# Input projection summed over features in four rounds beside the modulation blocks, and split products for the first block's other projections, on one Trainium2 core

## Chip, core and metric
One core of one Trainium2 chip runs the whole program. Its engines are PE (TensorE: matmuls, with PEld for the weight loads), DVE (VectorE), ACT (ScalarE), POOL (GpSimd) and SP (SyncE, which here only issues the loads of the weight stream). The metric is device microseconds of one execution, the median over the runs.

## What is computed
Two transformer blocks over 256 tokens of width 1024. All that the change touches lies in the first block, up to the peer queries:

```
ada = c @ w_ada + b_ada                       # shift1, scale1, gate1, shift2, scale2, gate2
h = rms_norm(x, g_norm1) * (1 + scale1) + shift1
z = h @ w_in                                  # 1024 x 3524: q, k, v, index q/k/w, pool, gates
q, k, ik = rms_norm of their parts
y_attn = dsa_attention(q, k, v, iq, ik, iw) @ w_up_attn     # keys chosen by index scores
y_pool = pool_mixer(zp, w_pool_grp, s_pool) @ w_up_pool
g_attn, g_pool = split(sigmoid(zg))
x = x + gate1 * ((g_attn * y_attn + g_pool * y_pool) @ w_out)
h2 = rms_norm(x, g_norm2) * (1 + scale2) + shift2
x = x + gate2 * peer_ffn(h2, ...)             # begins with h2 @ w_peer_q
```
The second block (a recurrent branch, a sparse attention and a feed-forward part) follows and isn't touched, apart from the numbers of the buffers that it uses.

## The kernel before
All large weights come as one stream of quarters of 128 x 1024 floats (512 KB) in an order that `plan()` writes out: four modulation blocks ada0 to ada3, the seven 512-column blocks of the input projection in0 to in6, up_pool, ada9, ada4, up_attn, out0, out1, pq0, pq1, and then the expert tables and the second block. Blocks in `PAIRED` stand in turn with a partner, a quarter of one and a quarter of the other: in1 with ada6, in6 with ada7, up_pool with ada8, out0 with ada5, out1 with ada10, pq1 with ada11. SP loads the quarters strictly in this order into a ring of four slots; it loads a slot again once its quarter has left it.

What a quarter does in its slot depends on `SPLIT`. A split quarter is rounded by ACT to fp32r (`high`, L977), POOL subtracts that from the quarter (`low`, L2071), and the slot is then free; PE multiplies the two halves with the two halves of the activation (`hTh`, `hTl`) in three matmuls (`product`, L344 to L346). `high` and `low` have four buffers each, numbered like the ring's slots, and ACT may round into one only after PE has finished with it. A plain quarter is read from the ring by PE as fp32 in one product (L342: up_pool, up_attn, out0, out1), or by DVE, which accumulates a modulation block weighted by c: per quarter two instructions, the first of a block L1558, the others L1560; PE then sums the block over the partitions with one-column matmuls (L513).

Each engine follows an order that is written out by hand, with semaphores between them. At the start PE turns the normalised x (L483) and sums ada0 to ada3. DVE makes scale and shift of all 1024 features (L1579, L1580), applies them chunk by chunk (L1443) to the turned x, ACT rounds the result to `hTh` (L1018), DVE subtracts (`hTl`, L1456). PE then multiplies in0, in1 and in2 one after the other, block by block, each into two of the PSUM banks 4 to 7. Then PE turns the index queries and keys (L655), multiplies in3, makes the index products (L668), multiplies in4, makes the pool means (L677), and multiplies in5 and in6. ACT copies each block to `Z` (L1083) and rounds quarters ahead of PE between its other duties (`ahead`). DVE accumulates ada6 right behind the making of hT, then normalises keys and queries (L1595), forms the index scores (L1620, L1622), chooses 64 keys by eight rounds of maximum and replacement (L1630 on), and accumulates ada7 and ada8. In the first attention (`attention("a1")`, eight units) each unit passes PE, DVE (maximum L1493), ACT (exponential L1046), DVE (row scaling L1508), PE (turning L608), ACT and DVE (copies L1055, L1515) and PE (values L624); DVE also accumulates a quarter of ada9 or ada4 in each. Behind it PE multiplies up_attn, turns the gated mix, sums ada6 to ada9, multiplies out0 and the first half of out1, sums ada4 and ada5 for gate1 (L508, L509), and multiplies the rest of out1; DVE accumulates ada5 and ada10 meanwhile and adds to x (L1694, L1695).

Of the kernel before, what the change touches and what calls it, by code (L numbers as in the profile page):

```python
# [87 lines left out]
PAIRED = {"in1": "ada6", "in6": "ada7", "up_pool": "ada8", "out0": "ada5", "out1": "ada10",  # L88
# [3 lines left out]
def plan():  # L92

    order = [f"ada{j}" for j in range(4)]
    for name in [f"in{i}" for i in range(Z1B)] + ["up_pool", "ada9", "ada4", "up_attn", "out0", "out1", "pq0", "pq1"]:
        order += [name] + [PAIRED[n] for n in [name] if n in PAIRED]
# [27 lines left out]
SPLIT = [NAME_AT[b].rstrip("0123456789") in ("in", "pq", "u", "v", "rx", "ry", "z", "ro", "ao", "oo", "fg", "fv",  # L124
                                                "dn") for b in range(N_QUARTERS)]


def nth_split(b):

    return sum(SPLIT[i] for i in range(b % RING, b + 1, RING))  # L130


def build_program(nc, a, out):
    ctx = ExitStack()
    with ctx:
# [84 lines left out]
        OT1 = take(4, S)  # L220
        late_acc = take(ADA_B - 4, NB)
        y_pool = XN1
        M1, MT1 = N1, NT1
# [98 lines left out]
        def wait_used(eng, name, q=QUARTERS - 1):  # L322
            b = quarter_no(name, q)
            if SPLIT[b]:
                eng.wait_ge(multiplied[b % RING], nth_split(b))
# [10 lines left out]
        def parts(b):  # L336
            return Pair((high[:, b % RING, :], low[:, b % RING, :]))
# [11 lines left out]

        TURNS = ("n1", "m1", "n2", "n3", "q2", "c2", "k2", "pz", "m2", "n4")  # L350
# [5 lines left out]
        KEPT = {"m1": KC, "q2": KC, "k2": KC, "c2": 2 * KC, "pz": KC}  # L356
# [14 lines left out]


# [32 lines left out]
        def free_slot(name, q, ins):  # L405
            b = quarter_no(name, q)
            ins.then_inc((multiplied if SPLIT[b] else left)[b % RING], 1)
# [71 lines left out]
        def _(pe):  # L479
# [24 lines left out]
            def ada(j):  # L504
# [6 lines left out]
                else:  # L511
                    for q in range(4):
                        last = pe.matmul(PS[:, 7, 4 * j + q:4 * j + q + 1], src[:, q * P:(q + 1) * P], ones[:, 0:1],  # L513
# [9 lines left out]
            def token_major(name, src, bank, per=2, rows=P, first=True, last=True, inner=NB, c0=0, norm=None,  # L523
                            bank_done=None, quarters=range(QUARTERS), mixed=False):


                for h in quarters[:-2] if bank_done else quarters:
# [3 lines left out]
                    if mixed:  # L531
                        pe.wait_ge(sem("mixed_split"), h + 1)
# [111 lines left out]
            def z1(i):  # L644
                if i >= 2:
                    pe.wait_ge(sem("z_kept"), 2 * (i - 1))
                token_major(f"in{i}", hT, lambda t, o, i=i: 4 + (2 * i + t) % 4, norm="n1" if i == 0 else None)

            for i in range(3):
                z1(i)  # L650
# [7 lines left out]

            turned1(5, Z)
# [3 lines left out]
            z1(3)  # L663
# [30 lines left out]
            token_major("up_pool", poolT, lambda t, o: 4 + (2 + 2 * t + o) % 4, per=1, inner=D)  # L694
# [4 lines left out]
            pe.wait_ge(sem("attn1_kept"), 2)  # L699
            token_major("up_attn", OT1, lambda t, o: 4 + 2 * t + o, per=1, inner=D, bank_done="up_done")  # L700
# [4 lines left out]
            pe.wait_ge(sem("turned_kept"), kept_by("m1", KC))  # L705

            def out1(*quarters, done=None):
                token_major("out1", MT1, lambda t, o: 5 + 2 * t, quarters=quarters, bank_done=done)

            token_major("out0", MT1, lambda t, o: 4 + 2 * t)  # L710
# [24 lines left out]
            def peer_u(m, r=0):  # L735
# [9 lines left out]
                last.then_inc(multiplied[b % RING], 1)  # L745
# [34 lines left out]
            def peer_v(m, r=0, first=False):  # L780
# [10 lines left out]
                last.then_inc(multiplied[b % RING], 1)  # L791
# [17 lines left out]
            for t in range(T):  # L809
                for half in range(2):  # L810
                    for m in pair:
# [4 lines left out]
                        if t and half:  # L816
                            last.then_inc(multiplied[b % RING], 1)
# [120 lines left out]
            for half in range(2):  # L938
                token_major(f"oo{half}", hT, lambda t, o, half=half: 4 + 2 * t + half, mixed=(half == 0),
# [21 lines left out]
        def _(act):  # L961
# [10 lines left out]
            def round_quarter(b, r=0):  # L972

                act.wait_ge(loaded[b % RING], 16 * (b // RING + 1) + 16 * r)
                if nth_split(b) > 1:
                    act.wait_ge(multiplied[b % RING], nth_split(b) - 1 + r)
# [1267 lines left out]
```

## Time and profile before

| | us |
|---|---|
| median of 3 runs (lowest, highest) | 1657.17 (1652.24, 1659.60) |
| profiled execution | 1656.26 |
| its span, first to last instruction | 1654.4 |
| PE busy | 1556.4 (94%) |
| POOL busy | 1103.9 (67%) |
| DVE busy | 1101.6 (67%) |
| ACT busy | 840.4 (51%) |

The profile is of one execution. Busy time counts an engine's instructions, not its waits. A row of the order of time gives the start in us, the duration, the engine, the line, what it writes and reads, the count of instructions merged into the row, and in brackets the idle time ahead of it with what ended it. PE's durations overlap, since matmuls are pipelined; the distance of two starts is the time that one costs.

### The profile page before, as it was taken

How to read it: one execution, taken by the hardware profiler on the slowest of the kernel's cores; microseconds unless marked ns; L12 is line 12 of the kernel's file. 1: busy time of each engine (PE TensorE's matmuls, PEld its weight loads, DVE VectorE, ACT ScalarE, POOL GpSimd, SP SyncE). 2: the span in 40 equal slices, each digit the busy share in tenths (PEclk: the TensorE clock that was granted, in tenths of full speed). 3: DMA queues.
4: the chain of work that ended last, by engine and by line, in shares of the span. 5: the costliest groups of instructions: out<-in, count | busy, mean ns of one | idle time of the engine just before them, and what ended most of it. 6: DMA issues, size and time to landing. Idle time of an engine off the chain costs nothing. (4 is left out here: it accounts for less than half of the span.)

```text
span 1654.4 us, 27016 instructions
## 1 busy us (share of the span) xinstructions
PE 1556.4 (94%) x9679; PEld 1359.3 (82%) x9679; DVE 1101.6 (67%) x1666; ACT 840.4 (51%) x1437; POOL 1103.9 (67%) x453
## 2 busy tenths in 40 slices
PE   2898898999999999999999999999999988999999
PEld 2685537999999999988888888888888756799987
DVE  5563645999937777768888888761756275368850
ACT  1454215555566666655445554547764354554443
POOL 0771006889986666658888888855985621688896
PEclk9999789999999999999999999999999889999999
DMA  7665355455454444435555555545554510455554
GB/s 278 207 230 203 127 181 201 165 178 178 153 190 141 140 141 141 141 127 190 190 194 193 196 190 191 198 141 176 192 192 140 166 52 26 153 179 182 187 179 140
DMA packets 77397, 280.07 MB, mean 169 GB/s; under 512 B 8577, under 2 KB 9089, under 8 KB 77186
## 3 DMA queue, kind: packets, MB, share of 16 engines
q1 hardware_dynamic: 76592, 276.68, 49.3%
q10 hardware_dynamic: 722, 2.27, 0.4%
q8 instruction: 55, 0.90, 0.2%
q14 instruction: 28, 0.23, 0.1%
HBM read 277.86 MB, written 1.05 MB: 169 GB/s over the span
## 5 line engine op out<-in xcount | busy, mean ns | idle before, releaser
L2071 POOL TENSOR_TENSOR low<-ring,high 128x1024 fp32r<-128x1024 f32 x449 | 1103.7, 2470 | 539.9 <-ACT high L977 539.3
L977 ACT ACTIVATE high<-ring 128x1024 fp32r<-128x1024 f32 x449 | 472.8, 1058 | 438.1 <-PE PS L346 381.7
L344 PE MATMUL PS<-hTh,high 128*128 128x256 f32 (+1 forms) x1648 | 472.7, 287 | 9.7 <-POOL low L2071 7.5
L346 PE MATMUL PS<-hTh,low 128*128 128x256 f32 (+1 forms) x1648 | 467.9, 284 | 0.0
L345 PE MATMUL PS<-hTl,high 128*128 128x256 f32 (+1 forms) x1648 | 467.8, 284 | 0.0
L344 PE MATMUL PS<-high,hTh 128*128 128x512 f32 x940 | 370.6, 394 | 14.4 <-POOL low L2071 5.9
L345 PE MATMUL PS<-low,hTh 128*128 128x512 f32 x940 | 367.9, 391 | 0.0
L346 PE MATMUL PS<-high,hTl 128*128 128x512 f32 x940 | 367.8, 391 | 0.0
L1801 DVE TENSOR_TENSOR hTl<-region,hTh 128x256 fp32r<-128x256 f32 x128 | 289.2, 2261 | 57.9 <-ACT hTh L1231 57.9
L344 PEld LDWEIGHTS PS<-hTh,high 128*128 128x128 f32 (+1 forms) x1648 | 316.3, 192 | 13.0 <-POOL low L2071 9.2
L345 PEld LDWEIGHTS PS<-hTl,high 128*128 128x128 f32 (+1 forms) x1648 | 316.2, 192 | 0.0
L346 PEld LDWEIGHTS PS<-hTh,low 128*128 128x128 f32 (+1 forms) x1648 | 315.8, 192 | 0.0
L344 PEld LDWEIGHTS PS<-high,hTh 128*128 128x128 f32 x940 | 177.9, 189 | 54.4 <-issue 10.4
L346 PEld LDWEIGHTS PS<-high,hTl 128*128 128x128 f32 x940 | 177.7, 189 | 37.3
L345 PEld LDWEIGHTS PS<-low,hTh 128*128 128x128 f32 x940 | 178.1, 189 | 36.4
L1204 ACT ACTIVATE onehot<-gate,gate_rest 128x128 fp32r<-128x128 f32 x256 | 82.1, 391 | 66.8 <-DVE gate L1763 66.8
L1560 DVE SCALAR_TENSOR_TENSOR region<-ring,cols,region 128x512 f32<-128x512 f32 x84 | 75.3, 897 | 49.6 <-DMA ring<-in_stream 46.5
L1774 DVE TENSOR_TENSOR region<-region,PS 128x256 f32<-128x256 f32 (+31 forms) x64 | 35.3, 551 | 61.6 <-PE PS L771 61.6
L342 PE MATMUL PS<-ring,region 128*128 128x512 f32 x128 | 63.5, 654 | 3.0 <-ACT region L1083 1.2
L771 PE MATMUL PS<-onehot 128*128 128x128 f32 x256 | 60.7, 276 | 0.0
L342 PEld LDWEIGHTS PS<-ring,region 128*128 128x128 f32 x128 | 26.1, 210 | 38.8 <-issue 31.5
L770 PE MATMUL PS<-onehot 128*128 128x128 f32 x256 | 57.1, 261 | 0.7 <-ACT onehot L1204 0.7
(283 smaller groups left out, 1535.1 us busy)
## 6 DMA issues: line engine op xcount, KB each, us to landing
ring<-in_stream SPq DMA_DIRECT2D x523, 512.0 KB, 3.3
X<-in_x SPq DMA_DIRECT2D x1, 1024.0 KB, 5.1
region<-in_band ACTq DMA_DIRECT2D x1, 1024.0 KB
result<-X SPq DMA_DIRECT2D x4, 256.0 KB, 2.0
region<-in_skeys ACTq DMA_DIRECT2D x1, 512.0 KB
region<-in_consts ACTq DMA_DIRECT2D x1, 352.0 KB, 3.4
region<-in_wpool ACTq DMA_DIRECT2D x1, 256.0 KB
cols<-in_cols SPq DMA_DIRECT2D x1, 208.0 KB, 5.1
```

Of the source, the lines that this page charges most:

```text
L342: return pe.matmul(out_, stat, mov, start=start, stop=stop, **kw)
L344: pe.matmul(out_, sh, mh, start=start, stop=False, **kw)
L345: pe.matmul(out_, sh, ml, start=False, stop=False, **kw)
L346: return pe.matmul(out_, sl, mh, start=False, stop=stop, **kw)
L770: pe.matmul(dst, rows[:, j, :], high_[:, j, :], start=True, stop=False)
L771: last = pe.matmul(dst, rows[:, j, :], rest[:, j, :], start=False, stop=True)
L977: act.activation(high[:, b % RING, :], ring[:, b % RING, :], ACT.Copy).then_inc(rounded[b % RING], 1)
L1204: ins = act.activation(fours(onehot[:, 2, g % 2, :])[:, j, :], fours(second[:, g % 2, :])[:, j, :], ACT.Copy, scale=gate_rest[:, 4 * g + j ...
L1560: ins = dve.scalar_tensor_tensor(ada_acc(j), w[:, c, :], col("cT", 2 * q + c), ada_acc(j), ALU.mult, ALU.add)
L1774: dve.tensor_tensor(v[:, 0:n, :], v[:, 0:n, :], placed[:, 0:n, :], ALU.mult)
L1801: dve.tensor_tensor(lo, src, hi.bitcast(F32), ALU.subtract).then_inc(sem("weights_split"), 1)
L2071: pool.tensor_tensor(low[:, b % RING, :], ring[:, b % RING, :], high[:, b % RING, :].bitcast(F32), ALU.subtract).then_inc(left[b % RING], 1)
```

## The change
The four modulation blocks are cut anew: ada j (j = 0 to 3) now holds scale and shift of feature chunks 2j and 2j+1. They are loaded in rounds with the blocks of `HEAD`: four quarters of ada j, then quarter j of in1, of in0 and of in2. In each round PE sums block j, DVE makes two chunks of hT, and PE multiplies quarter j of in1, in0 and in2, so that six PSUM banks stay open over four rounds. ada6 moves from in1 to in4, and its accumulation on DVE from ahead of the norms to behind them. The first half of in3 stands ahead of the turning of the index queries.

up_pool, up_attn, out0 and out1 become split products. The activations for them are split too: poolT into two parts of `onehot` by ACT and POOL, the attention's output and the turned mix into `hTh` and `hTl` by ACT and DVE. ACT rounds the quarters at places written out among its other work. The buffers `high` and `low` are numbered by the count of split quarters (`part`), no longer by the ring's slot.

```diff
-PAIRED = {"in1": "ada6", "in6": "ada7", "up_pool": "ada8", "out0": "ada5", "out1": "ada10",
+HEAD = ("in1", "in0", "in2")
+PAIRED = {"in4": "ada6", "in6": "ada7", "up_pool": "ada8", "out0": "ada5", "out1": "ada10",
           "pq1": "ada11"}
...
+    if name in ORDER[0:QUARTERS]:
+        return (QUARTERS + len(HEAD)) * ORDER.index(name) + q
+    if name in HEAD:
+        return (QUARTERS + len(HEAD)) * q + QUARTERS + HEAD.index(name)
...
+SPLIT_NO = [0] + np.cumsum(SPLIT).tolist()
+def part(b):
+    return SPLIT_NO[b] % RING
 def nth_split(b):
-    return sum(SPLIT[i] for i in range(b % RING, b + 1, RING))
+    return SPLIT_NO[b] // RING + 1
...
# PE
-            norm_transposes("n1", XN1)
-            for j in range(4):
+            turn_pair(0)
+            for j in range(QUARTERS):
                 wait_used(pe, f"ada{j}")
                 ada(j)
-            for i in range(3):
-                z1(i)
+                for name in HEAD:
+                    z1(int(name[2:]), (j,))
+                if j + 1 < QUARTERS:
+                    turn_pair(j + 1)
+            z1(3, (0, 1))
...
             turned1(7, N1).then_inc(sem("ik1_turned"), 1)
-            z1(3)
+            z1(3, (2, 3))
...
-            token_major("up_pool", poolT, lambda t, o: 4 + (2 + 2 * t + o) % 4, per=1, inner=D)
+            pe.wait_ge(sem("pool_split"), 1)
+            token_major("up_pool", pool_parts.rearrange_all(S), lambda t, o: 4 + (2 + 2 * t + o) % 4, per=1, inner=D)
...
-            token_major("up_attn", OT1, lambda t, o: 4 + 2 * t + o, per=1, inner=D, bank_done="up_done")
+            pe.wait_ge(sem("attn1_split"), 2)
+            token_major("up_attn", hT, lambda t, o: 4 + 2 * t + o, per=1, inner=D, bank_done="up_done")
...
-            token_major("out0", MT1, lambda t, o: 4 + 2 * t)
+            token_major("out0", hT, lambda t, o: 4 + 2 * t, mixed=MIXED1)
...
# ACT, attention("a1")
+                    if tag == "a1" and u >= n - 2:
+                        ahead("up_attn", u - (n - 2), 0)
...
# ACT
-            ahead("in0", 0, 1)
-            split_high("n1")
+            for j in range(KC // 2):
+                ahead(HEAD[0], j, 0)
+                act.wait_ge(sem("norm_shifted"), nth_norm("n1", KC // 2, j + 1))
+                act.activation(hTh[:, 2 * j:2 * j + 2, :], normed1[:, 2 * j:2 * j + 2, :],
+                               ACT.Copy).then_inc(sem("norm_high"), 1)
+                ahead(HEAD[2], j, 0)
...
             z1(6)
+            ahead("up_pool", 1, 0)
...
-            keep_turned("m1", MT1)
+            ahead("out0", 1, 0)
+            mixed_high("m1")
+            ahead("out0", 2, 0)
             act.wait_ge(sem("ada_summed"), 8)
             act.activation(adaT[:, 24:40], PS[:, 7, 24:40], ACT.Copy).then_inc(sem("ada_copied"), 1)
+            ahead("out1", 1, 0)
             for i in range(2):
                 act.wait_ge(sem("ada_summed"), 9 + i)
                 act.activation(gate1[:, i * NB:(i + 1) * NB], PS[:, i, :],
                                ACT.Copy).then_inc(sem("gate1_kept"), 1)
+            ahead("out1", 3, 0)
...
# DVE, in place of ada(0) to ada(3), one scale and shift, and split_low
+            for j in range(KC // 2):
                 ada(j)
+                four, pair = slice(4 * j, 4 * j + 4), slice(2 * j, 2 * j + 2)
+                dve.wait_ge(sem("ada_summed"), j + 1)
+                link(dve.tensor_tensor(adaT[:, four], PS[:, 2, four], cols[:, b0 + 4 * j:b0 + 4 * j + 4], ALU.add))
+                link(dve.scalar_tensor_tensor(adaT[:, 4 * j:4 * j + 2], adaT[:, 4 * j:4 * j + 2], 1.0,
+                                              cols[:, g0 + 2 * j:g0 + 2 * j + 2], ALU.add, ALU.mult))
+                dve.wait_ge(sem("turned"), turned_by("n1", j + 1))
+                for i in range(2):
+                    ins = dve.tensor_scalar(normed1[:, 2 * j + i, :], PS[:, 3, i * S:(i + 1) * S], ...)
+                ins.then_inc(sem("norm_shifted"), 1)
+                dve.wait_ge(sem("norm_high"), nth_norm("n1", KC // 2, j + 1))
+                dve.tensor_tensor(hTl[:, pair, :], normed1[:, pair, :], hTh[:, pair, :].bitcast(F32), ALU.subtract)
-            ada(6)
...
             normed1_heads(slice(0, 9), 3, [(0, 0, 0, H1, 1), (512, K1, H1, 1, 2)], "qk1_normed")
+            ada(6)
...
             attention("a1")
+            for t in range(T):
+                dve.tensor_tensor(hTl[:, 0:4, qs], PS[:, 6 + t, :] ..., hTh[:, 0:4, qs].bitcast(F32), ALU.subtract)
...
# POOL
-            for b in range(START["in0"], first):
+            for b in range(first):
+                if b == quarter_no("up_pool", 0):
+                    pool.wait_ge(sem("pool_rounded"), 1)
+                    pool.tensor_tensor(low_, poolT ..., high_.bitcast(F32), ALU.subtract)
                 if SPLIT[b]:
                     lower_quarter(b)
```

## Rows read from the trace of the kernel before

**Rows 1.** The page's first part: busy time of each engine, share, instructions.
```profile
PE 1556.4 (94%) x9679; PEld 1359.3 (82%) x9679; DVE 1101.6 (67%) x1666; ACT 840.4 (51%) x1437; POOL 1103.9 (67%) x453
```

**Rows 2.** PE in order of time: start, duration, line, idle before.
```profile
19.00 1.87 PE L513 MATMUL PS<-ones,region 128*128 128x1 f32 x8 [2.59 <-DVE region L1560]
...
45.45 0.77 PE L344 MATMUL PS<-high,hTh 128*128 128x512 f32 x1 [4.42 <-DVE hTl L1456]
...
46.44 0.63 PE L346 MATMUL PS<-high,hTl 128*128 128x512 f32 x1
...
50.51 0.40 PE L344 MATMUL PS<-high,hTh 128*128 128x512 f32 x1
...
51.20 0.39 PE L344 MATMUL PS<-high,hTh 128*128 128x512 f32 x1
...
84.20 0.82 PE L655 MATMUL PS<-ident,region 128*128 128x128 f32 x6
...
108.40 3.61 PE L677 MATMUL PS<-region 128*128 128x256 f32 x16
...
202.99 4.29 PE L513 MATMUL PS<-ones,region 128*128 128x1 f32 x32
```

**Rows 3.** POOL in order of time, lowerings of the head.
```profile
49.41 9.91 POOL L2071 TENSOR_TENSOR low<-ring,high 128x1024 fp32r<-128x1024 f32 x4 [4.66 <-ACT high L977]
...
73.39 19.03 POOL L2071 TENSOR_TENSOR low<-ring,high 128x1024 fp32r<-128x1024 f32 x8 [0.94 <-ACT high L977]
```

**Rows 4.** DVE in order of time, from the first block to the key selection.
```profile
13.26 5.69 DVE L1560 SCALAR_TENSOR_TENSOR region<-ring,cols,region 128x512 f32<-128x512 f32 x7
...
41.27 1.20 DVE L1580 SCALAR_TENSOR_TENSOR adaT<-adaT,cols 128x8 f32<-128x8 f32 x1
42.51 1.90 DVE L1443 TENSOR_SCALAR region<-PS,adaT 128x256 f32<-128x256 f32 x4
...
49.54 2.82 DVE L1560 SCALAR_TENSOR_TENSOR region<-ring,cols,region 128x512 f32<-128x512 f32 x1
...
63.02 7.22 DVE L1560 SCALAR_TENSOR_TENSOR region<-ring,cols,region 128x512 f32<-128x512 f32 x4 [1.28 <-DMA ring<-in_stream]
...
77.17 3.54 DVE L1595 TENSOR_TENSOR region<-region 128x128 f32<-128x128 f32 x2
...
91.32 2.66 DVE L1595 TENSOR_TENSOR region<-region 128x512 f32<-128x512 f32 x4
99.18 0.35 DVE L1620 TENSOR_SCALAR region<-PS,region 128x128 f32<-128x128 f32 x1 [5.20 <-ACT PS L1124]
...
102.59 0.11 DVE L1630 MEMSET region<- 64x64 f32 x1
...
118.57 0.49 DVE L1558 TENSOR_SCALAR region<-ring,cols 128x512 f32<-128x512 f32 x1
```

**Rows 5.** Stages: PE, PEld, DVE, ACT, POOL busy (instructions), clock, DMA share, GB/s.
```profile
0.00:45.40 45.40, 11.11 (x48) 10.40 (x48) 28.78 (x49) 8.94 (x17) 4.85 (x6) 1.00 0.77 273
...
207.00:246.00 39.00, 37.26 (x74) 14.73 (x73) 16.49 (x25) 5.03 (x11) 0.00 (x0) 0.88 0.48 171
```

**Rows 6.** The tile ring, 10 to 60 us: durations min/median/max, load times.
```profile
L2071 POOL TENSOR_TENSOR low<-ring,high x6: 2335/2390/2837, 40.1 to 56.9; 128x1024 fp32r<-128x1024 f32 x6
...
DMA to landing us min/median/max: 3.1/4.7/5.7
```

**Rows 7.** Groups by line, PE, 140 to 246 us: the plain products.
```profile
L342 PE MATMUL PS<-ring,region 128*128 128x512 f32 x128 | 63.5, 654 | 3.0 <-ACT region L1083 1.2 <-DMA ring<-in_stream 0.9 <-ACT region L1155 0.7
```

**Rows 8.** ACT and DVE in order of time, attention's tail and x1's last addition.
```profile
174.66 0.38 ACT L1055 ACTIVATE region<-PS 128x256 f32<-128x256 f32 x1
...
176.99 0.69 DVE L1508 TENSOR_TENSOR region<-region 128x512 f32<-128x512 f32 x1
...
177.94 1.53 DVE L1560 SCALAR_TENSOR_TENSOR region<-ring,cols,region 128x512 f32<-128x512 f32 x2
...
246.07 0.69 DVE L1695 TENSOR_TENSOR X<-X,PS 128x512 f32<-128x512 f32 x1
```

More of the change, by code:

```diff
@@ L85 @@
 NCOL = _at
-PAIRED = {"in1": "ada6", "in6": "ada7", "up_pool": "ada8", "out0": "ada5", "out1": "ada10",
+HEAD = ("in1", "in0", "in2")
+PAIRED = {"in4": "ada6", "in6": "ada7", "up_pool": "ada8", "out0": "ada5", "out1": "ada10",
           "pq1": "ada11"}
 def plan():
-    order = [f"ada{j}" for j in range(4)]
-    for name in [f"in{i}" for i in range(Z1B)] + ["up_pool", "ada9", "ada4", "up_attn", "out0", "out1", "pq0", "pq1"]:
+    order = [f"ada{j}" for j in range(4)] + list(HEAD)
+    for name in [f"in{i}" for i in range(len(HEAD), Z1B)] + ["up_pool", "ada9", "ada4", "up_attn", "out0", "out1", "pq0", "pq1"]:
         order += [name] + [PAIRED[n] for n in [name] if n in PAIRED]
@@ L324, in wait_used @@
             if SPLIT[b]:
-                eng.wait_ge(multiplied[b % RING], nth_split(b))
+                eng.wait_ge(multiplied[part(b)], nth_split(b))
             else:
@@ L336, in parts @@
         def parts(b):
-            return Pair((high[:, b % RING, :], low[:, b % RING, :]))
+            return Pair((high[:, part(b), :], low[:, part(b), :]))
         def product(pe, out_, stat, mov, start, stop, **kw):
@@ L744, in peer_u @@
                                    hT[:, c, :], start=(c == 0), stop=(c == KC - 1))
-                last.then_inc(multiplied[b % RING], 1)
+                last.then_inc(multiplied[part(b)], 1)
             pe.wait_ge(sem("scores_kept"), 8)
@@ L790, in peer_v @@
                                        skip_group_check=True)
-                last.then_inc(multiplied[b % RING], 1)
+                last.then_inc(multiplied[part(b)], 1)
             pe.wait_ge(sem("ada_kept"), 4)
@@ L816, in _ @@
                         if t and half:
-                            last.then_inc(multiplied[b % RING], 1)
+                            last.then_inc(multiplied[part(b)], 1)
                     if not (t and half):
@@ L975, in round_quarter @@
                 if nth_split(b) > 1:
-                    act.wait_ge(multiplied[b % RING], nth_split(b) - 1 + r)
-                act.activation(high[:, b % RING, :], ring[:, b % RING, :],
-                               ACT.Copy).then_inc(rounded[b % RING], 1)
+                    act.wait_ge(multiplied[part(b)], nth_split(b) - 1 + r)
+                act.activation(high[:, part(b), :], ring[:, b % RING, :],
+                               ACT.Copy).then_inc(rounded[part(b)], 1)
             def ahead(name, q=QUARTERS - 1, n=RING - 1):
@@ L1019, in split_high, with mixed_high @@
                     ins.then_inc(sem("norm_high"), 1)
+            def mixed_high(tag):
+                for c in range(0, KC, 2):
+                    act.wait_ge(sem("turned"), turned_by(tag, c // 2 + 1))
+                    act.activation(hTh[:, c:c + 2, :], PS[:, c // 2, :].rearrange("p (c s) -> p c s", c=2),
+                                   ACT.Copy).then_inc(sem("mixed_rounded"), 1)
             def keep_turned(tag, dst, scale=None, shift=None):
@@ L1099, in _ @@
             root1(slice(9, 10), "ik1_summed", 1.0 / HD, 0)
-            ahead("in2", 1)
             z1(2)
-            ahead("in3", 0)
+            ahead("in3", 1, 2)
             act.wait_ge(sem("ik1_turned"), 1)
@@ L1380, in _ @@
                     ahead(f"ao{half}", q)
-            for c in range(0, KC, 2):
-                act.wait_ge(sem("turned"), turned_by("m2", c // 2 + 1))
-                act.activation(hTh[:, c:c + 2, :], PS[:, c // 2, :].rearrange("p (c s) -> p c s", c=2),
-                               ACT.Copy).then_inc(sem("mixed_rounded"), 1)
+            mixed_high("m2")
             for half in range(2):
```

118 lines of the change are left out of this document (75 added, 43 removed).

## The prediction
> **What bounds the kernel now.** I read the page first, then the table of stages, then the orders of time of PE, DVE, ACT, POOL and the stream's queue up to 290 us. PE is busy 94% of the span [rows 1], so only what lets PE start earlier, wait less or do less can count. The change touches only the stretch up to about 282 us; behind it the same instructions follow, and I carry the shift at 282 us to the end unchanged. Before 45.45 us PE has almost nothing to do: it sums the first modulation block at 19.00 and waits until the fourth is there; the first product of the input projection stands at 45.45, 4.42 us behind the last sum [rows 2]. A product of 128x512 is three matmuls and takes 51.20 - 50.51 = 0.69 us; at 46.44 one matmul still takes 0.63 where the later ones take 0.39 [rows 2]. That is the lower of the clock's two levels (1.2 GHz), behind a stretch in which PE mostly stood; eight such matmuls cost about 1.6 us.
>
> The second reading is DVE beside POOL. Four lowerings of POOL follow each other from 49.41 on [rows 3]; DVE's accumulation (two SBUF inputs) that falls beside them takes 2.82 us, where seven in a row without POOL take 5.69, 0.81 each [rows 4]. At 77.17 two small multiplications take 3.54 us [rows 4], in the middle of eight lowerings back to back [rows 3]. These DVE instructions end just where a POOL instruction ends: each stands still for the rest of a lowering of 2.39 us, gets one turn, and the next one stands again. The eight instructions of a modulation block, some 6.2 us alone, took from about 49 to 70.24 us beside in1's loads and lowerings [rows 4]. In the stage of the out projections POOL does nothing now [rows 5], so DVE is free there.
>
> **The change, part by part.** The profiled execution took 1656.26 us (span 1654.4), 0.05% under the median of 1657.17; the sum is made against 1656.26.
>
> *A. The four rounds.* In round j PE sums modulation block j, DVE forms scale, shift and the low part of two feature chunks, PE multiplies a quarter each of in1, in0, in2 (12 products, 12 x 0.69 = 8.3 us) and turns the next pair. T is the start of a round's products. T0: the sum of 19.00 ends at 20.9, and the chain of 4.42 us loses two of its four shift instructions (half of 1.90) [rows 2, 4]: T0 = 24.3. From T to the next T I follow what ends last, which is the ring, since SP's queue issues in order. The fourth quarter of the next modulation block needs the slot of this round's in2 quarter. ACT can round in0 and in2 only behind its copy of hT's high part, so POOL lowers them from T + 0.2 on: 2 x 2.39 and a turn of DVE between, T + 5.1. Then the load, 4.7 us (3.1 to 5.7) [rows 6], with the next in1 and in0 quarters queued behind it; two accumulations, 1.5; the sum on PE, 4.29/4 = 1.1 [rows 2]; the chain again, 3.5. Together 15.9 us a round. From below it is PE's own work: 8.3 + 0.5 + 1.1 + 2.4 (the chain without the one microsecond that the small accumulation at 41.27 lost to POOL [rows 4]) = 12.3; from above that accumulation meets the whole lowering of the next in1 quarter: 17.7. I take 15.9, since those loads are the nearest [rows 6]. T3 = 24.3 + 3 x 15.9 = 72.0; PE stands idle ahead of each round's products, as it did ahead of 45.45, so the last ones end at 72.0 + 8.3 + 1.6 = 81.9. Now this point lies at 84.20 [rows 2]: A = -2.3 (ends -13.1 and +3.1).
>
> *B. The sixth modulation block moves behind the query and key norms.* It was accumulated beside in1, off the path. Now it is loaded with in4, DVE takes it between the norms and the index scores, and PE waits for the scores ahead of the pool means (108.40 [rows 2]). Two quarters of in3 now stand ahead of the turned indices: 81.9 + 5.5 = 87.4 against 84.20, +3.2; the end of the norms goes from 93.98 [rows 4] to 97.2, and 1 more for a lowering of in4 that they meet: 98.2. Then the eight instructions. With two loads in series behind DVE's own releases they take at least 1.3 + 4.7 + 1.5 + 1.5 = 9 us; beside in1 the same eight took 21.2. Three lowerings (two of in4, the first of in5) can fall on them; I take two of 2.4, so 14 us. Scoring takes 102.59 - 99.18 = 3.4 [rows 4]. 98.2 + 14 + 3.4 = 115.6 against 108.40: A and B together +7.2. Without POOL's brake it is 97.2 + 9 + 3.4 = 109.6, +1.2; with A at its lower end as well, -9.9; with both upper ends +16. Queued behind DVE's wait are the selection of keys (16.0 us, 102.59 to 118.57 [rows 4]) and block ada7, whose first quarter frees the slots for in6's last quarter; that is multiplied some 12 us behind the selection (1.4 + load 4.7 + 1.1 + 2.4 + 2.7), at 143.6. PE itself has 32 products (22 us), the pool sums of 3.6 [rows 2] and the small sums ahead of that point, so I add nothing.
>
> *C. up_pool as split products:* 16 products of 0.99 (average of all plain ones, 63.5/64 [rows 7]) become 0.69. But ACT rounds the third and fourth quarter only behind the sigmoid, which now runs beside the plain products, and POOL lowers them behind that; so PE waits for these two about as long as it saves. 0 (-4.8 if it had them in time, +2.4 for one lowering more).
>
> *D. The tail of the first attention.* ACT now rounds a quarter of up_attn in each of the last four steps, and POOL lowers it. The first rounding falls behind the copy at 174.66, its lowering on 176.1 to 178.5. DVE wants its row scaling (two SBUF inputs) at 176.99 and gets it then; the second lowering (179.3 to 181.7) holds the first accumulation of 177.94, the third (182.3 to 184.7) the second [rows 8]. The last scaling then starts near 185.5, about 6 us late, and up_attn's fourth quarter, whose slot that second accumulation frees, a little later still: up to +7.3. From below +1.9: the added subtraction (0.7) and the fourth quarter's load. The chain has no POOL beside it now, so no row shows the brake here; the two-input rows of 49.54 and 77.17 [rows 4] are the nearest. I take +6.
>
> A rule of the Trainium skill bears on D: by "SBUF — State Buffer", section "Who interferes with whom", a VectorE instruction with two SBUF inputs and a GpSimd instruction that reads SBUF exclude each other for a whole instruction. The trace agrees at 49.54 and 77.17 [rows 4]; no row shows it for the row scaling. By the rule the sum below stands; by that scaling's own undisturbed 0.69 us [rows 8] D would be +1.9 and the sum 4.1 us less.
>
> *E. up_attn, out0, out1.* 48 products at 0.99 less 0.69 would give 14 us if PE were the bound. In up_attn PE gains some 3 us, but DVE's gating and the small work ahead of it set the pace: 0. In the out projections the fourth quarter of out0 and all of out1 can only be loaded once DVE has begun ada5, which stands in turn with them in the stream. From the end of the sums of 202.99: copy, adds and ada5's first quarter 2.3; load 4.7, rounding 1.1 and lowering 2.4 of out0's fourth quarter, 10.4; the same again for out1's second quarter in the same slot, some 18; its products, 20.6; the two gate sums, 24.8. Only then does ACT copy the gate (0.6) and round out1's last two quarters, and POOL lowers the second until 1.1 + 2 x 2.4 behind that, 31.3; 8 products (5.5) and a cold start (1.6) end at 38.5, DVE's two instructions on x1 (1.4) at 39.9. Now it is 246.76 - 207.28 = 39.5 [rows 2, 8]. +0.4 (-3 to +3). PE stands idle for 6.5 us ahead of the last two quarters; that is the new wait.
>
> *F. The rounding buffers counted by split quarter* let ACT run further ahead beside ada11: between nothing and one lowering of 2.39, -1. The host's new order of columns costs nothing at run time; the hT halves of m1 are made beside the 4.29 us of sums.
>
> Sum: +7.2 + 0 + 6 + 0.4 - 1 = +12.6; 1656.26 + 12.6 = **1668.9 us**.
>
> **Rivals.** *Same:* DVE passes POOL cheaply in the new places, B at +1.2, D at +1.9: 1.2 + 1.9 + 0.4 - 1 = +2.5, 1658.8 us. For it: DVE's reads of PSUM stay short beside POOL (42.51 [rows 4]); against it: the accumulations and two-input products do not [rows 4].
> *Faster:* the rounds run at PE's pace. Place: the load of a round's last modulation quarter; it decides from a round of 12.4 us down. Then A and B give -9.9, D +1.9, E 0.4, F -1: -8.6, 1647.7 us. For it: the stream moves 273 GB/s in the first 45 us [rows 5], 1.9 us a quarter, 13.4 for seven: only a little more would do; against it: it must not stop for POOL at all.
>
> **How the numbers follow.** A measurement of this kernel tells about 0.5% (8.3 us) from no change. Forecast 0.50, its own range 1661 to 1680; same 0.26; faster 0.24. A part of the forecast's range (0.08) lies under 1665.5, so slower 0.42, same 0.34, faster 0.24. The range leaves out 0.2: 1644 to 1679.
>
> **What would show it.** In the trace after: the first product near 24 us, rounds of about 16 us; PE idle ahead of the pool means with DVE's scores as the releaser; row scalings of over 2 us in the tail of the attention; an idle PE of 6 us ahead of the last two quarters of out1. The prediction is wrong if rounds take 13 us or less, or if ada6's eight instructions are done within 9 us.

## The result and the profile after

The changed kernel takes **1669.84 us** (median of 4 runs, 1668.99 to 1672.12) against 1655.49 for the kernel before in the same session: a ratio of 1.0101, 95% interval 1.0072 to 1.0131 (the two medians alone give 1.0087), so it is slower by about 1%. The forecast was 1668.9. The profiled execution took 1672.12 us, the longest of the four; its span is 1670.3, 15.9 more than before.

First the page's part 1: PE is busy six microseconds less than in [rows 1] and DVE 40 more.
```profile
PE 1550.4 (93%) x9743; PEld 1377.1 (82%) x9743; DVE 1141.3 (68%) x1674; ACT 857.3 (51%) x1454; POOL 1147.2 (69%) x470
```
PE in order of time (start, duration, line, idle before it and its releaser) answers to [rows 2]:
```profile
23.77 0.77 PE L357 MATMUL PS<-high,hTh 128*128 128x512 f32 x1 [3.03 <-DVE hTl L1655]
...
40.22 0.76 PE L357 MATMUL PS<-high,hTh 128*128 128x512 f32 x1 [4.08 <-DVE hTl L1655]
...
49.88 0.60 PE L672 MATMUL PS<-ident,region 128*128 128x128 f32 x4
...
51.01 1.05 PE L534 MATMUL PS<-ones,region 128*128 128x1 f32 x8 [0.53 <-DVE region L1624]
...
56.25 0.77 PE L357 MATMUL PS<-high,hTh 128*128 128x512 f32 x1 [4.19 <-DVE hTl L1655]
...
66.83 0.95 PE L534 MATMUL PS<-ones,region 128*128 128x1 f32 x8
...
71.78 0.77 PE L357 MATMUL PS<-high,hTh 128*128 128x512 f32 x1 [4.00 <-DVE hTl L1655]
...
88.11 0.81 PE L695 MATMUL PS<-ident,region 128*128 128x128 f32 x6
...
104.35 0.50 PE L357 MATMUL PS<-high,hTh 128*128 128x512 f32 x1 [1.33 <-POOL low L2147]
...
110.75 0.50 PE L357 MATMUL PS<-high,hTh 128*128 128x512 f32 x1 [3.37 <-POOL low L2147]
...
115.55 2.83 PE L718 MATMUL PS<-region 128*128 128x256 f32 x12 [0.18 <-DVE region L1696]
...
133.52 1.31 PE L695 MATMUL PS<-ident,region 128*128 128x128 f32 x10 [1.66 <-ACT region L1186]
...
164.95 0.49 PE L610 MATMUL PS<-region 64*128 64x128 f32 x4 [2.15 <-ACT region L1204]
...
198.58 0.50 PE L357 MATMUL PS<-high,hTh 128*128 128x512 f32 x1 [2.18 <-DVE hTl L1721]
...
217.63 4.04 PE L534 MATMUL PS<-ones,region 128*128 128x1 f32 x32
...
252.73 0.76 PE L357 MATMUL PS<-high,hTh 128*128 128x512 f32 x1 [6.45 <-POOL low L2147]
...
264.82 3.49 PE L504 MATMUL PS<-ident,region 128*128 128x128 f32 x16 [3.81 <-ACT region L1047]
```
The rounds start at 23.77, 40.22, 56.25 and 71.78: 16.45, 16.03 and 15.53 us. In the second, the products end at 49.88, where the next turn stands; the sum follows at 51.01, 0.53 us late for DVE's last accumulation. In the third it follows the turn at 66.83 without a wait, and so it does in the first, at 35.19. The indices are turned at 88.11 (84.20 before), the pool means begin at 115.55 (108.40). From there four marks carry the shift: the turn of the query heads 133.52 (126.30 before: +7.2), the first logits of the attention 164.95 (157.42: +7.5), up_attn 198.58 (184.44: +14.1), the turn of the next block's norm, n2, 264.82 (249.12: +15.7). Behind it nothing more is gained or lost: 269.46 against 253.75 for the peer queries, 298.39 against 282.72 for their scores. The same four marks before:
```profile
126.30 1.31 PE L655 MATMUL PS<-ident,region 128*128 128x128 f32 x10 [1.66 <-ACT region L1134]
...
157.42 0.49 PE L589 MATMUL PS<-region 64*128 64x128 f32 x4 [2.16 <-ACT region L1148]
...
184.44 16.10 PE L342 MATMUL PS<-ring,region 128*128 128x512 f32 x32 [0.70 <-ACT region L1155]
...
249.12 2.74 PE L483 MATMUL PS<-ident,region 128*128 128x128 f32 x16 [3.82 <-ACT region L1006]
```

DVE in order of time, the end of a round, the sixth modulation block, and the attention's tail:
```profile
49.41 1.54 DVE L1624 SCALAR_TENSOR_TENSOR region<-ring,cols,region 128x512 f32<-128x512 f32 x2 [0.92 <-DMA ring<-in_stream]
...
101.32 4.31 DVE L1624 SCALAR_TENSOR_TENSOR region<-ring,cols,region 128x512 f32<-128x512 f32 x3
...
109.29 2.73 DVE L1624 SCALAR_TENSOR_TENSOR region<-ring,cols,region 128x512 f32<-128x512 f32 x2 [1.75 <-DMA ring<-in_stream]
...
184.24 2.04 DVE L1572 TENSOR_TENSOR region<-region 128x512 f32<-128x512 f32 x1
...
186.54 5.58 DVE L1624 SCALAR_TENSOR_TENSOR region<-ring,cols,region 128x512 f32<-128x512 f32 x2
...
203.22 2.33 DVE L1736 TENSOR_SCALAR sp<-sp 126x11 f32<-126x11 f32 x1
```
POOL beside it:
```profile
183.30 2.43 POOL L2147 TENSOR_TENSOR low<-ring,high 128x1024 fp32r<-128x1024 f32 x1 [24.04 <-ACT high L1018]
186.48 5.09 POOL L2147 TENSOR_TENSOR low<-ring,high 128x1024 fp32r<-128x1024 f32 x2 [0.75 <-ACT high L1018]
...
203.12 4.84 POOL L2147 TENSOR_TENSOR low<-ring,high 128x1024 fp32r<-128x1024 f32 x2 [3.97 <-ACT high L1018]
```
The row scaling of 184.24 ends 0.5 us behind the lowering of 183.30 and takes 2.04 us, against 0.69 in [rows 8]; two accumulations take 5.58 against 1.53 there. Last, the first half of a round's products (the stretch, its length, then PE, PEld, DVE, ACT, POOL busy, granted clock, DMA share, GB/s; a granted clock of 0.50 is the 1.2 GHz level, 1.00 the 2.4 GHz level):
```profile
40.22:45.00 4.78, 4.78 (x15) 3.87 (x16) 4.64 (x3) 0.95 (x2) 4.70 (x2) 0.69 0.28 102
```

### The profile page after: what moved, and what is told of

Read it like the earlier page. It is cut to its first block and busy times, and to the rows that moved or that the text cites. A ratio compares the mean times of both kernels' runs of the same rounds, so it can differ in the third digit from the quotient of the medians.

```text
span 1670.3 us, 27136 instructions
## 1 busy us (share of the span) xinstructions
PE 1550.4 (93%) x9743; PEld 1377.1 (82%) x9743; DVE 1141.3 (68%) x1674; ACT 857.3 (51%) x1454; POOL 1147.2 (69%) x470
## 5 line engine op out<-in xcount | busy, mean ns | idle before, releaser
L2147 POOL TENSOR_TENSOR low<-ring,high 128x1024 fp32r<-128x1024 f32 x465 | 1144.6, 2474 | 512.5 <-ACT high L1018 511.9
L1018 ACT ACTIVATE high<-ring 128x1024 fp32r<-128x1024 f32 x465 | 488.6, 1057 | 446.2 <-PE PS L359 367.6
L357 PE MATMUL PS<-high,hTh 128*128 128x512 f32 x988 | 396.3, 401 | 36.6 <-DVE hTl L1655 15.3
L358 PE MATMUL PS<-low,hTh 128*128 128x512 f32 x988 | 392.0, 397 | 0.0
L359 PE MATMUL PS<-high,hTl 128*128 128x512 f32 x988 | 391.7, 396 | 0.0
L357 PEld LDWEIGHTS PS<-high,hTh 128*128 128x128 f32 x988 | 190.5, 193 | 81.0 <-issue 23.4
L358 PEld LDWEIGHTS PS<-low,hTh 128*128 128x128 f32 x988 | 190.9, 193 | 39.3
L1624 DVE SCALAR_TENSOR_TENSOR region<-ring,cols,region 128x512 f32<-128x512 f32 x84 | 100.2, 1192 | 23.2 <-DMA ring<-in_stream 20.0
L1291 ACT ACTIVATE hTh<-region 128x256 fp32r (+1 forms) x128 | 51.0, 400 | 0.0
L811 PEld LDWEIGHTS PS<-onehot 128*128 128x128 f32 x256 | 49.2, 192 | 0.9 <-DVE onehot L1846 0.9
```

The costliest lines, as they stand in the source:

```text
L357: pe.matmul(out_, sh, mh, start=start, stop=False, **kw)
L358: pe.matmul(out_, sh, ml, start=False, stop=False, **kw)
L359: return pe.matmul(out_, sl, mh, start=False, stop=stop, **kw)
L811: pe.matmul(dst, rows[:, j, :], high_[:, j, :], start=True, stop=False)
L1018: act.activation(high[:, part(b), :], ring[:, b % RING, :], ACT.Copy).then_inc(rounded[part(b)], 1)
L1291: act.activation(hTh[:, m % 4, :], region[:, bass.ds(m * S + r * (4 * S), S)], ACT.Copy).then_inc(sem("weights_rounded"), 1)
```

## The experiments

Theory: the loss is a sum of separate places in which DVE, braked by POOL, or the ring's order is late. Marks are those named above; a shift is against the changed kernel's profile unless said otherwise.

**One half at a time.** Run e1 takes the product part out, e2 the head:
```
e1: -SPLIT = (..., "up_pool", "up_attn", "out", ...), pool_parts, hT halves of m1
    +poolT, OT1, MT1 and plain products as in the kernel before
e2: kernel before + SPLIT, part(b), pool_parts, attn1/mixed halves, ahead(...) of the change
```


> The changed kernel with up_pool, up_attn, out0 and out1 as plain products again; the four rounds in six banks and the sixth modulation block behind the norms stay. Theory (the loss is the sum of separate places, each with its own wait): terms A and B alone, in6 ends 6.6 us later than in the kernel before and everything behind it moves by that, +6 to +7.5 us. Rival 1 (the head is worth nothing or a gain by itself and the loss comes from the split products): 0 or less. Rival 2 (the parts disturb each other, for instance ada8 or the stream only because both are there): a shift at in6 that is not 6.6 us.

> The kernel before with its own head, but up_pool, up_attn, out0 and out1 as split products and the rounding buffers counted by split quarter. Theory: terms C, D, E and F alone, +0.9, +6.6, +1.6 and 0, so the attention's up projection starts 7 to 8 us later and the end is +8 to +9.5 us. With run e1 the two add up to the whole change's 15.9 us within 1.5 us. Rival: the split arithmetic pays by itself (48 products at 0.69 instead of 0.99 us, -14 us), and only the later head spoils it: then faster than the kernel before by 5 us or more.

Measured: e1 1.0034 (1.0014 to 1.0054), 5.6 us; e2 1.0079 (1.0056 to 1.0103), 13 us. Together 1.13% against 1.01% for the whole: they add within their intervals, and neither half pays. In e1 the query heads are turned at 135.02 (+8.7 over before), the first logits stand at 164.89 (+7.5) and n2's turn at 256.56 (+7.4), near the forecast of +6 to +7.5. e2's time lies above its forecast of +8 to +9.5, while its profiled execution, the fastest of its six, has n2 at 254.38, only +5.3. In e2 the way from the first logits to up_attn takes 33.56 us against 27.02 before and 33.63 in the changed kernel, with the head untouched: the tail's loss belongs to the split products alone. This is the steadiest of the differences: 33.55 to 33.76 us in all eight profiles in which up_attn is split and POOL isn't held, 26.35 to 27.30 in the five in which it is plain. The rival that they pay by themselves is refuted.

**What closes a round.** e3 lets ACT round in0 ahead of its copy of hT:
```
-                ahead(HEAD[0], j, 0)
+                ahead(HEAD[1], j, 0)
```


> The changed kernel with ACT rounding in0's quarter of a round ahead of its copy of hT's high part, not behind it; nothing else. Theory (a round is the ring's loop: lowering of in0 and in2, load, accumulation, sum, chain): one lowering of 2.4 us leaves the loop, rounds of about 13.6 us instead of 15.5 to 16.5, turn of the indices near 81 us instead of 88.1, end -5 to -7 us. Rival 1 (the rounds hang on something else: the stream's rate or DVE's accumulations): rounds unchanged within 0.5 us. Rival 2 (DVE's chain, which then meets that lowering, loses what the ring gains): rounds of 15 to 16.5 us, the low part of hT taking over 2 us beside POOL.

The rounds stay: starts 24.27, 40.66, 57.95, 74.34; time 1.0119 (1.0093 to 1.0145). But DVE's accumulations no longer wait for a load there and end at 48.61, 8 us into the round. PE of run e3 in order of time:
```profile
51.56 0.60 PE L672 MATMUL PS<-ident,region 128*128 128x128 f32 x4
52.00 0.95 PE L534 MATMUL PS<-ones,region 128*128 128x1 f32 x8
57.95 0.76 PE L357 MATMUL PS<-high,hTh 128*128 128x512 f32 x1 [5.00 <-DVE hTl L1655]
```
and the first half of that round's products (columns as above):
```profile
40.66:45.50 4.84, 4.83 (x12) 3.78 (x13) 4.56 (x5) 0.01 (x1) 2.39 (x1) 0.50 0.30 116
```
The products run from 40.66 to 51.56, 10.9 us instead of the forecast's 8.3, since their first 5 us fall on the 1.2 GHz level (granted 0.50); the sum, ready since 48.6, stands behind them in PE's order. The theory "the ring alone" falls. Two loops of nearly equal length can close a round: in the changed kernel PE waits for the accumulation 0.53 us in the second round and not at all in the first and third. e9 and e10 test this by keeping PE busy ahead of the rounds, without and with e3's edit:
```
+                for _ in range(4 if j else 0):
+                    pe.matmul(PS[:, 6, 0:NB - P], zeros[:, :], XN1[:, 0, 0:NB - P], start=False, stop=False,
+                              skip_group_check=True)
                 for name in HEAD:
                     z1(int(name[2:]), (j,))
```


> The changed kernel with TensorE given something to do in the idle 4 us ahead of the second to fourth round: four plain matmuls of a zero matrix on 384 columns (estimate 0.74 us each, from 0.99 for 512), added to a partial sum that they leave unchanged. Theory (two loops close a round at nearly the same time, TensorE's own products with the lower clock level in their first half, and the ring's last load of a modulation block): the products of a round take 8.5 to 9 us instead of 10.2 to 10.7, but the ring still ends the round, so rounds of 15 to 16 us, end -2 to 0 us. Rival (TensorE's clock alone sets the round): rounds of 13.5 to 14.5 us, -4 to -6 us.

> Run e3 (in0 rounded ahead of the hT copy, which took the ring's last load out of the loop) with the same filler. Theory (with the ring out of the loop, TensorE's products at the lower level and the sum behind them are the round): products of 8.5 to 9 us, rounds of 14 to 15 us instead of e3's 16.4 to 17.3, turn of the indices 4 to 6 us earlier than in e3. Rival 1 (the clock does not follow the filler, or the filler delays the products): rounds unchanged. Rival 2 (DVE's chain beside POOL sets the round): rounds unchanged although the products take under 9 us.

In e9 a round's products start at the high level, and the sum now waits 1.40 us for DVE:
```profile
40.38 0.47 PE L358 MATMUL PS<-high,hTh 128*128 128x512 f32 x1 [1.88 <-DVE hTl L1660]
...
50.65 1.05 PE L535 MATMUL PS<-ones,region 128*128 128x1 f32 x8 [1.40 <-DVE region L1628]
```
The stretch of that round's first products:
```profile
40.38:45.00 4.62, 4.62 (x20) 3.84 (x21) 4.48 (x3) 0.96 (x2) 4.53 (x2) 1.00 0.24 82
```
The indices are turned at 84.56 (e9) and 84.14 (e10), 3.6 and 4.0 us earlier than in the changed kernel; in e3 it was 90.86. Five profiles with one and the same head (the changed kernel, e1, e4, e6, e7) have this mark between 87.96 and 90.92, so e3 lies within their scatter, and e9 is 3.4 us ahead of the earliest. So taking the ring out of the loop alone gains nothing, keeping PE busy alone some 3.5 us, and both together 0.4 more. What the ring is worth once PE is fast isn't measured cleanly, since the filler did not always warm PE: e10's second round still had 0.64 granted. That it comes next shows in e9's sums, which wait for the accumulation again (1.40 and, a round later, 0.90 us), and in e10's, which do not. The times, 1.0111 (1.0078 to 1.0144) and 1.0114 (1.0081 to 1.0148), are too coarse to show 4 us.

e5 moves the sum, on top of e3:
```
                 for name in HEAD[0:2]:
                     z1(int(name[2:]), (j,))
+                if j + 1 < QUARTERS:
+                    turn_pair(j + 1)
+                    wait_used(pe, f"ada{j + 1}")
+                    ada(j + 1)
                 z1(int(HEAD[2][2:]), (j,))
```


> The kernel of run e3 (in0 rounded ahead of the hT copy) with TensorE summing the next modulation block ahead of a round's in2 products, not behind them. Run e3 left the rounds at 16.4 to 17.3 us although DVE's accumulations there ended 8 us into the round with no wait for a load; TensorE's products took about 10.5 us of a round, its first four at the 1.2 GHz level (0.43 us a matmul against 0.23), and the next sum stood behind them. Theory (a round is TensorE's own products, at the lower level for its first 5 us, then sum, then chain, one behind the other): the sum moves to 8 to 9 us into the round, the chain of 4 us runs beside in2's products, rounds of 12.5 to 14 us, turn of the indices at 79 to 83 us against 88.1, end -5 to -9 us. Rival 1 (the ring, as the prediction had it, still closes the loop: the last load of a modulation block): rounds 15.5 us or more, DVE's last accumulation waiting for a DMA. Rival 2 (DVE's chain beside POOL's lowerings): rounds 15 us or more with the chain over 6 us.

PE of run e5 in order of time:
```profile
38.78 0.77 PE L357 MATMUL PS<-high,hTh 128*128 128x512 f32 x1 [2.32 <-DVE hTl L1658]
...
46.94 1.05 PE L534 MATMUL PS<-ones,region 128*128 128x1 f32 x8 [0.58 <-DVE region L1627]
53.70 0.47 PE L357 MATMUL PS<-high,hTh 128*128 128x512 f32 x1 [2.84 <-DVE hTl L1658]
```
Rounds of 14.5 and 14.9 us, the indices at 82.42 (-5.7), the query heads at 126.41 (-7.1); 1.0078 (1.0055 to 1.0101) against the whole change's 1.0101, some 4 us, though the two intervals overlap. The marks show the PE loop, since 82.42 lies 5.5 us ahead of the earliest of the five; the rounds end half to one microsecond above the expectation, since from the sum's end to the next products the chain takes 5.7 us here, beside POOL.

**The sixth block.** e6:
```
             dve.tensor_copy(NT1[:, 5, :], ...)
+            ada(6, (0, 1))
...
-            ada(6)
+            ada(6, (2, 3))
```


> The changed kernel with DVE accumulating the first two quarters of the sixth modulation block before the query and key norms (behind its copy of the index keys, where it stands idle from 89.4 to 93.8 us) and only the other two behind them. Theory (the eight accumulations hold the slots for in4's later quarters and DVE's scores): the last four end 4 to 6 us earlier, PE's waits of 1.33 and 3.37 us in in4 shrink to under 2 us together, in6 ends 4 to 6 us earlier, end -4 to -6 us. Rival 1 (the first quarters of the block come too late or the accumulations only push the norms back): within 1.5 us. Rival 2 (the pool means' place is set by PE's own work and ACT's copies): PE's waits move, in6's end does not.

PE of run e6, in4's last quarters and the pool means:
```profile
104.53 0.50 PE L357 MATMUL PS<-high,hTh 128*128 128x512 f32 x1 [1.15 <-POOL low L2148]
108.12 0.50 PE L357 MATMUL PS<-high,hTh 128*128 128x512 f32 x1 [0.54 <-POOL low L2148]
112.92 2.40 PE L718 MATMUL PS<-region 128*128 128x256 f32 x10 [1.78 <-DVE region L1697]
```
The second wait shrinks from 3.37 to 0.54, the first hardly, from 1.33 to 1.15, and DVE's scores become the releaser, 1.78 us. From the turn of the indices to that of the query heads it takes 41.6 us instead of 45.4: 3.8 gained, just under the 4 to 6 expected, and 2.4 against the shortest of the other profiles with the changed order (44.0 to 45.5). The time, 1.0101 (1.0079 to 1.0124), does not show it.

**The tail.** e4 holds POOL:
```
+                if b == quarter_no("up_attn", 0):
+                    pool.wait_ge(sem("a1_norm"), 8)
                 if SPLIT[b]:
                     lower_quarter(b)
```


> The changed kernel with POOL waiting for the last row scaling of the first attention before it lowers up_attn's quarters; ACT's roundings stay where they are. Theory (POOL's lowerings brake DVE's row scalings and ada4's accumulations): every row scaling takes 0.7 us again, up_attn starts 4 to 6 us earlier than 198.58, but its third and fourth quarters come 2 to 4 us after the first two, and since DVE's small products of the decay, not PE, set the end of up_attn, 2 to 5 us remain of it at the end. Rival 1 (ACT's four roundings or the fourth quarter's load delay the tail): up_attn starts at 197 to 199 as before and the end does not move. Rival 2 (the held lowerings only move the brake into the decay stretch): up_attn starts earlier, but the turn of m1 not.

DVE of run e4 in order of time:
```profile
184.29 0.69 DVE L1572 TENSOR_TENSOR region<-region 128x512 f32<-128x512 f32 x1
...
185.23 1.53 DVE L1624 SCALAR_TENSOR_TENSOR region<-ring,cols,region 128x512 f32<-128x512 f32 x2
...
192.84 6.19 DVE L1727 TENSOR_TENSOR region<-region 128x1024 f32<-128x1024 f32 x2
```
PE of run e4:
```profile
192.98 0.80 PE L357 MATMUL PS<-high,hTh 128*128 128x512 f32 x1 [2.58 <-DVE hTl L1721]
...
211.69 3.67 PE L504 MATMUL PS<-ident,region 128*128 128x128 f32 x16 [6.19 <-DVE region L1751]
215.16 6.83 PE L534 MATMUL PS<-ones,region 128*128 128x1 f32 x32
...
252.57 0.76 PE L357 MATMUL PS<-high,hTh 128*128 128x512 f32 x1 [6.46 <-POOL low L2147]
```
With POOL held and ACT unchanged the scalings and accumulations are at their own length again, and up_attn starts 28.24 us behind the first logits instead of 33.63: the brake is POOL's, rival 1 falls. Yet nothing is left of it at 252.57. First, the brake moves to the next two-input instructions (the gating of y_pool, 6.19 us instead of 3.05). Second, PE then stands 6.19 us, and the 32 small sums behind take 6.83 us at the 1.2 GHz level (0.50 granted from 211.70 to 222.00) instead of 4.04 (0.89 granted). Time 1.0124 (1.0099 to 1.0149): no gain.

**The order on ACT in out1.** e7:
```
-            ahead("out1", 1, 0)
+            ahead("out1", 3, 0)
             for i in range(2):
                 ... gate1 copies
-            ahead("out1", 3, 0)
```


> The changed kernel with ACT rounding out1's last two quarters ahead of its two copies of the gate instead of behind them; nothing else. Theory (the idle 6.45 us ahead of out1's last two quarters is ACT's order: the quarters have landed when ACT still waits for the sums of ada10): that wait falls to under 1.5 us, x1 ends 5 to 6.5 us earlier, end -5 to -6.5 us. Rival (the fourth quarter's load or POOL sets it): the wait stays over 4 us.

PE's idle time there falls from 6.45 to 2.68 us, not under 1.5:
```profile
250.55 0.77 PE L357 MATMUL PS<-high,hTh 128*128 128x512 f32 x1 [2.68 <-POOL low L2146]
```
The last quarter is rounded at 246.70, when its load has landed, and lowered until 250.4: behind ACT's order the load and POOL were next. From up_attn to n2's turn it takes 63.26 us instead of 66.24; but the other profiles with the same split products and POOL not held spread from 63.56 (e2) to 69.80 (e3) there, so that e7 shows the shorter wait and not what it is worth. The time, 1.0069 (1.0049 to 1.0088), points the same way, and its interval overlaps that of the changed kernel (1.0072 to 1.0131).

**All that helped, together,** and up_attn plain (e8); the same with the small scale instruction reading PSUM (e11); and the kernel before once more (e12):
```
e8 = e5 + e6 + e7, and -SPLIT "up_attn" (OT1, plain product, no ahead("up_attn", ...))
e11 = e8, and
-  dve.scalar_tensor_tensor(adaT[:, 4*j:4*j+2], adaT[:, 4*j:4*j+2], 1.0, cols[... g0 ...], add, mult)
+  for i in range(2): dve.tensor_scalar(adaT[:, 4*j+i], PS[:, 2, 4*j+i], cols[... g0 ...], adaT[:, 16+2*j+i], mult, add)
```


> The edits of runs e5, e6 and e7 together, and up_attn as a plain product again (no roundings and lowerings in the attention's tail); up_pool, out0 and out1 stay split. Theory: -5 to -9 (e5), -4 to -6 (e6), -6.6 (term D back, of which run e4 suggests that a part is lost in the out projections), -5 to -6.5 (e7): 15 to 25 us under the changed kernel, that is 1645 to 1655 us and not above the kernel before. Rival (the gains hide each other, since the stream's order and the ring set the whole stretch): 5 to 12 us under the changed kernel, still above the kernel before.

> Run e8 with DVE's small scale instruction of each round (two SBUF inputs of 128x2, 0.16 us alone, 2.0 to 2.1 us beside a lowering in e8) replaced by two column instructions that read PSUM and take their scalars per partition. Theory (what makes DVE stand beside POOL is the second SBUF input, not DVE work as such): 0.1 to 0.2 us each beside the lowering, the chain 1.7 us shorter in three rounds, turn of the indices 4 to 5.5 us earlier than in e8, end -3 to -5.5 us. Rival (any DVE instruction at that place stands until the lowering is done): the new ones take 2 us too, no gain.

> The kernel before itself, on the same chip as the three others: what one execution differs from another without any change. In run e8 the last products of the first block's queries started 5.9 us earlier than in the kernel before's profile, but the whole took the same; the difference went piecemeal behind 288 us, where the granted clock lay lower (0.76 and 0.90 against 0.86 and 0.97 in the two stretches of 10 us from there). Theory (that is scatter of the clock between executions): the shift between this profile and the first one grows or shrinks by 2 to 6 us behind 288 us as well. Rival: this profile agrees with the first within 1 us everywhere.

e8: 1655.63 us, 1.0006 (0.9984 to 1.0027): the whole loss is back, nothing is won over the kernel before. The n2 turn lies at 243.17, 21.65 us earlier than in the changed kernel: 8.45 up to the query heads, 7.3 between the first logits and up_attn, 5.9 from there. e11: 1.0035 (1.0012 to 1.0059), no gain over e8. Its DVE rows show why, the last two beside this stretch of POOL:
```profile
61.32 9.88 POOL L2149 TENSOR_TENSOR low<-ring,high 128x1024 fp32r<-128x1024 f32 x4 [5.87 <-ACT high L1022]
```
```profile
49.70 0.96 DVE L1662 TENSOR_TENSOR hTl<-region,hTh 128x512 fp32r<-128x512 f32 x1 [0.77 <-ACT hTh L1132]
...
62.07 0.47 DVE L1649 TENSOR_SCALAR adaT<-PS,cols,adaT 128x1 f32<-128x1 f32 x2 [1.15 <-PE PS L535]
...
64.41 2.17 DVE L1662 TENSOR_TENSOR hTl<-region,hTh 128x512 fp32r<-128x512 f32 x1 [0.77 <-ACT hTh L1132]
```
The new pair takes 0.47 us beside POOL (62.07), as the theory has it, but the next instruction with two SBUF inputs, hT's low part, then stands for the lowering (2.17 instead of 0.69): the indices are turned at 80.44, 2.8 us earlier than in e8, and not 4 to 5.5.

e12 took 1.0004 (0.9981 to 1.0026) of the kernel before, but its profile differs from the first one by 6.85 us already at the first products of the peer queries, 253.75 there and 246.90 here. Two stretches of e12:
```profile
183.00:193.00 10.00, 9.75 (x23) 4.48 (x24) 5.17 (x25) 0.20 (x1) 0.00 (x0) 1.00 0.29 101
...
206.00:219.00 13.00, 13.00 (x30) 5.30 (x28) 3.99 (x6) 0.00 (x0) 0.00 (x0) 0.98 0.58 214
```
In the first profile the stretches 184 to 194 and 207 to 220 had 0.76 and 0.78. The same instructions, in the plain products, took 64.7 us from up_attn to n2's turn there, 59.0 here. So executions of one kernel differ by 6 us with PE's granted clock. The theory had looked for that behind 288 us; from n2's turn to the end the two differ by only 1.9 us (1405.3 and 1407.1).

## Why the prediction was right, and where not

The end, 1668.9 against 1669.84, came from terms of which most were right in size and some in cause. That it came within 1 us is luck: the forecast shift was +12.6 us, the marks up to n2's turn show +15.7 and the medians +14.4, and runs of the kernel before spread over 7 us by themselves.

**A, right in size, wrong in what closes a round.** First product 24.3 forecast, 23.77 measured; round 15.9 against 16.0 on average; indices 87.4 against 88.11. The loop through the ring is there (a wait for a load in the last accumulation at 49.41), but it ended last in the second round alone, by 0.53 us; in the first and third PE's own loop did. The step that failed is "from below it is PE's own work: 8.3 + 0.5 + 1.1 + 2.4 = 12.3". It counted the lower clock once, for the last round; each round falls to it, since PE stands 4 us ahead of each. The products took 9.7 us in the changed kernel's second round (40.22 to 49.88, 0.69 granted in its first half), 11.0 in its first and 10.9 in e3's second, not 8.3; and the chain, from the sum's end to the next products, took 4.0 to 4.2 us and not 2.4. So PE's loop is as long as the ring's. The rival *Faster* was thus out of reach by a faster stream: e3 freed the ring and gained nothing.

**B, the sum right, its parts not,** which is luck too. 115.6 forecast, 115.55 measured. The norms end at 100.81 (98.2 forecast), the eight instructions take 11.2 us (14). And PE's wait is not ahead of the pool means (0.18 us) but in in4's third and fourth quarter (1.33 and 3.37, POOL): the block's accumulations hold the ring's slots, which the forecast had only for in6. e6 shows this for the fourth quarter; the third's wait stayed at 1.15 there, and its cause is open.

**C** is +0.3 us (7.53 - 7.22), in e2 +1.7 (0.16 us ahead of before at the first logits, 1.88 ahead at the query heads); the waits of 1.97 and 1.19 us for POOL eat the shorter products, as forecast.

**D, +6 forecast, +6.6 measured,** by the mechanism named. The two accumulations stood, as forecast (5.58 us); the row scaling at the first lowering stood as well (2.04 us), where the working had it pass. The rule of the Trainium skill, "SBUF — State Buffer", section "Who interferes with whom", held for the row scaling, and e4 shows it by taking POOL away. What the forecast did not see is that this term cannot be had back by holding POOL: what is freed is lost in the gating of y_pool and in PE's clock.

**E, +0.4 forecast, +1.6 measured** (66.24 - 64.68 from up_attn to n2's turn). The new wait of 6.5 us ahead of out1's last quarters stands there with 6.45. ACT's order is 3.8 us of it (e7), the load and POOL the rest. But this term isn't fixed by the profiles: with the split products the stretch takes 63.56 to 69.80 us (e2, e3), with the plain ones 59.02 to 64.80 (e12, e1), so single pairs give anything from -1 to +11; the means differ by about 3.

**F, -1 forecast, 0 measured:** the two waits of 1.70 and 1.20 us for POOL in the peer queries are still there (1.63 and 1.19 before).

Two bounds of the forecast were added up wrongly, without effect on the sum: with A at its lower end B gives -9.6, not -9.9 (*Faster* at 1648.0), and with the upper ends that are given +15, not +16. Of the rivals, *Same* needed DVE to pass POOL cheaply: it did not. It stays open why e8's profile, 21.65 us ahead of the changed kernel at n2's turn, is only 16.0 ahead in its span; behind that mark, where the code is the same in all of them, the profiled executions take 1403 to 1411 us.

## What to carry to other kernels

When work is cut into rounds to fill an idle engine, write out each loop that must close in a round, every engine in its program order, and price PE's products at the clock that they will have after the round's own idle time. Holding the disturbing engine back for a while only moves its stalls to the instructions behind (e4); the tail came back when the work that disturbs was taken out (e8, 7.3 us there). Where GpSimd lowerings run back to back, count the next VectorE instruction with two SBUF inputs as waiting for one of them, and ask which one comes next when that one is moved.

## What was not expected of the hardware

The 32 small sums of a modulation took 4.04 us in the changed kernel, with 0.89 granted, and 6.83 in e4, with 0.50: small matmuls of one column lose to the lower clock level nearly as much as large ones (0.43 us from start to start instead of 0.23). And a VectorE instruction with one input, the scaling of 126x11 elements, took 2.33 us beside the lowerings of 203.12 where its neighbours take 0.17. The Trainium skill, "SBUF — State Buffer", section "Who interferes with whom", counts tensor_scalar, under conditions, among those that can contend with GpSimd; the trace agrees here. In e11 the same operation reading PSUM did not stand (0.47 us for two, at 62.07).
